# Two of a heavy expert's fourteen down chunks multiplied as plain float32 from the raw weights

## What was changed

Of the heavy expert's seven activation blocks, block 2 and the two down chunks that it serves are handled differently. ScalarE and VectorE skip both chunks, and TensorE reads the raw buffer itself, as plain float32, with one product in place of three. The block's activations are copied to a float32 tile, and its low part is not made. The raw buffer of such a chunk is free only when TensorE has used it. The semaphore counts of the skipped work are added by the neighbouring chunk.

```diff
+WHOLE_BLOCK = 2
+def whole(step):
+    return step.b == HEAVY_JOB and step.chunk.which == "d" and step.chunk.k0 * PART // NC == WHOLE_BLOCK
...
-            sp.wait_ge(lo_ready, number(AT_MOE, back + 1, PER, l))
+            sp.wait_ge(split_used if back >= 0 and is_whole(back, l) else lo_ready, number(AT_MOE, back + 1, PER, l))
...
         def act_hi_moe(act, i, l):
+            if is_whole(i, l):
+                return
             wait_landed_moe(act, i, l)
-            act.wait_ge(split_used, number(AT_MOE, i - SPLIT + 1, PER, l))
+            back = i - SPLIT
+            if back >= 0 and is_whole(back, l):
+                back -= SPLIT
+            act.wait_ge(split_used, number(AT_MOE, back + 1, PER, l))
             for c in range(0, KC, KC // 2):
+                skipped = 2 if c and is_whole(i + 1, l) else 0
                 nc.scalar.activation(whi[i % SPLIT][:, c:c + KC // 2, :], moe_raw(i, l)[:, c:c + KC // 2, :],
-                                     ACT.Copy).then_inc(hi_ready, 1)
+                                     ACT.Copy).then_inc(hi_ready, 1 + skipped)
...
-                        nc.scalar.activation(ahi2[:, p * NC:(p + 1) * NC], h_tp(p), ACT.Copy).then_inc(h_hi, 1)
+                        hi = act_whole[:, :] if p == WHOLE_BLOCK else ahi2[:, p * NC:(p + 1) * NC]
+                        nc.scalar.activation(hi, h_tp(p), ACT.Copy).then_inc(h_hi, 1)
...
         def dve_lo_moe(dve, i, l):
+            if is_whole(i, l):
+                return
...
-            op.then_inc(lo_ready, 1)
+            skipped = 1 if is_whole(i + 1, l) else 0
+            op.then_inc(lo_ready, 1 + skipped)
...
-                        V.tensor_tensor(alo2[:, p * NC:(p + 1) * NC], h_tp(p), ahi2[:, p * NC:(p + 1) * NC],
-                                        ALU.subtract).then_inc(h_lo, 1)
+                        if p == WHOLE_BLOCK:
+                            dve.sem_inc(h_lo, 1)
+                        else:
+                            V.tensor_tensor(alo2[:, p * NC:(p + 1) * NC], h_tp(p), ahi2[:, p * NC:(p + 1) * NC],
+                                            ALU.subtract).then_inc(h_lo, 1)
...
+            def whole_step(i, chunk, j):
+                rows_of, weights = act_whole[:, :], moe_raw(i, j)
+                for c in range(chunk.k):
+                    k = chunk.k0 + c - WHOLE_BLOCK * NC // PART
+                    for h in range(WIDE // NC):
+                        op = mm(acc[:, HEAVY_JOB, h, :], rows_of[:, k * PART:(k + 1) * PART],
+                                weights[:, c * (WIDE // NC) + h, :], start=False, stop=False)
+                op.then_inc(split_used, 1)
...
-                    pe.wait_ge(lo_ready, number(AT_MOE, i + 1, PER, j))
-                    (light_step if b else heavy_step)(i, chunk)
+                    if is_whole(i, j):
+                        wait_landed_moe(pe, i, j)
+                        whole_step(i, chunk, j)
+                    else:
+                        pe.wait_ge(lo_ready, number(AT_MOE, i + 1, PER, j))
+                        (light_step if b else heavy_step)(i, chunk)
```

More of the change, by code:

```diff
@@ L430, in build @@
         moe.close()
+        plain = ExitStack()
+        sb("below_act_whole", [PART, WHOLE_BLOCK * NC], stack=plain)
+        act_whole = sb("act_whole", [PART, NC], stack=plain)
+        plain.close()
         ahead = ExitStack()
@@ L681, in landed, with is_whole @@
             return 16 * (c0 // RAW + i // RAW + 1) + 16 * (per // RAW) * l
+        def is_whole(i, l):
+            return whole((FIRST if first(l) and i < PER else PAIR).steps[i % PER])
         def ring_at(i, l):
```

## The computation

```python
def swiglu(h, wg, wu, wd):
    return (jax.nn.silu(h @ wg) * (h @ wu)) @ wd

def moe_swiglu(h, w_router, wg, wu, wd):
    ...
    top_v, top_i = lax.top_k(logits, TOP_K)          # 2 of 8 experts for each token
    ...
    for e in range(N_EXPERTS):
        y = y + gate[:, e:e + 1].astype(xt.dtype) * swiglu(xt, wg[e], wu[e], wd[e])
```

## Where the time went without the edit

| | before |
|---|---|
| median of 3 runs | 1589.66 us (1588.79 to 1591.21) |
| the profiled execution | 1587.91 us, span 1586.1 us |
| PE (TensorE matmul) busy | 1518.3 us, 96% |
| DVE (VectorE) busy | 1293.6 us, 82% |
| ACT (ScalarE) busy | 1091.3 us, 69% |
| read from HBM | 460.29 MB |
| share of PE in the chain that ended last | 73% |
| mean granted TensorE clock | 0.986 |

### Profiler output for the unedited kernel

How to read it: one execution, slowest core, us unless ns; L and a number is a source line. 1 busy time by engine, 2 the same in 40 slices (tenths; PEclk the granted TensorE clock), 3 DMA queues, 4 the chain that set the end, 5 groups by cost and what they waited for, 6 DMA issues and landing times.

```text
span 1586.1 us, 20833 instructions
## 1 busy us (share of the span) xinstructions
PE 1518.3 (96%) x7379; PEld 1259.1 (79%) x7379; DVE 1293.6 (82%) x1595; ACT 1091.3 (69%) x1435; POOL 117.6 (7%) x242
## 2 busy tenths in 40 slices
PE   6999999999999999699999999999899999999995
PEld 5788788888888888588887788788788787788784
DVE  5686585566545556789999999999999999999998
ACT  3664564645434364278888788888788878788876
POOL 3333431101000010100000000000000000000000
PEclk9999999999999999699999999999999999999998
DMA  9645444535546554369999999999999999999995
GB/s 328 202 157 172 156 158 136 182 115 186 173 146 201 195 179 159 131 240 373 391 398 406 390 378 387 386 407 403 379 387 387 391 409 400 375 387 386 398 409 226
DMA packets 203364, 462.70 MB, mean 292 GB/s; under 512 B 7934, under 2 KB 12428, under 8 KB 203132
## 3 DMA queue, kind: packets, MB, share of 16 engines
q1 hardware_dynamic: 200304, 453.80, 78.3%
q0 software_dynamic: 1904, 5.38, 1.3%
q10 hardware_dynamic: 1052, 2.19, 0.4%
HBM read 460.29 MB, written 1.05 MB: 291 GB/s over the span
## 4 chain that ended last, share of the span: by engine, by line
PE 73%; DVE 11%; DMA 9%; issue 2%; DVEq 2%; ACT 2%; SPq 0%; ACTq 0%
PE ps L2149 8%; PE ps L2151 8%; PE ps L2150 8%; PE ps L2605 7%; PE ps L2607 7%; PE ps L2606 7%; PE ps L2620 6%; DVE wlo_sb L1373 6%; PE ps L2621 6%; DMA raw_sb<-moe_wu 6%; PE ps L2658 2%; DMA raw_sb<-w_in 2%; ACT whi_sb L998 2%; PE ps L2567 1%; DMA raw_sb<-moe_wg 1%
## 5 line engine op out<-in xcount | busy, mean ns | idle before, releaser
L1373 DVE TENSOR_TENSOR wlo_sb<-raw_sb,whi_sb 128x1024 fp32r<-128x1024 f32 x662 | 771.9, 1218 | 37.3 <-ACT whi_sb L998 34.7
L998 ACT ACTIVATE whi_sb<-raw_sb 128x1024 fp32r<-128x1024 f32 x662 | 657.1, 1051 | 153.1 <-PE ps L2607 97.8
L1365 DVE TENSOR_TENSOR wlo_sb<-raw_sb,whi_sb 128x1024 fp32r<-128x1024 f32 (+2 forms) x198 | 230.2, 1204 | 145.6 <-ACT whi_sb L990 144.6
L990 ACT ACTIVATE whi_sb<-raw_sb 128x1024 fp32r<-128x1024 f32 (+2 forms) x198 | 192.3, 1022 | 163.5 <-PE ps L2151 132.1
L2149 PE MATMUL ps<-whi_sb,xlo_sb 128*128 128x512 f32 (+2 forms) x544 | 213.0, 392 | 3.8 <-DVE xlo_sb L1412 3.8
L2151 PE MATMUL ps<-whi_sb,xhi_sb 128*128 128x512 f32 (+2 forms) x544 | 208.7, 384 | 0.0
L2150 PE MATMUL ps<-wlo_sb,xhi_sb 128*128 128x512 f32 (+2 forms) x544 | 208.7, 384 | 0.0
L2605 PE MATMUL ps<-whi_sb,xlo_sb 128*128 128x512 f32 x448 | 181.2, 405 | 4.5 <-DVE wlo_sb L1373 3.8
L2607 PE MATMUL ps<-whi_sb,xhi_sb 128*128 128x512 f32 x448 | 175.4, 392 | 0.0
L2620 PE MATMUL ps<-whi_sb,xhi_sb 128*128 128x512 f32 x448 | 175.1, 391 | 0.0
L2621 PE MATMUL ps<-wlo_sb,xhi_sb 128*128 128x512 f32 x448 | 174.6, 390 | 0.0
(11 more groups left out here) (394 smaller groups left out, 2127.0 us busy)
## 6 DMA issues: line engine op xcount, KB each, us to landing
raw_sb<-moe_wg SPq DMA_DIRECT2D x113, 1024.0 KB, 9.9
raw_sb<-moe_wd SPq DMA_DIRECT2D x112, 1024.0 KB, 10.5
raw_sb<-moe_wu SPq DMA_DIRECT2D x109, 1024.0 KB, 10.6
raw_sb<-w_in SPq DMA_DIRECT2D x40, 1024.0 KB, 5.1
raw_sb<-w_out SPq DMA_DIRECT2D x16, 1024.0 KB, 5.1
raw_sb<-ffn_wg SPq DMA_DIRECT2D x10, 1024.0 KB, 5.1
raw_sb<-ffn_wu SPq DMA_DIRECT2D x10, 1024.0 KB, 5.2
raw_sb<-ffn_wd SPq DMA_DIRECT2D x10, 1024.0 KB, 5.0
```

Of the source, the lines that this page charges most:

```text
L990: nc.scalar.activation(whi[i % SPLIT][:, c:c + k // 2, 0:n], raw[i % RAW][:, c:c + k // 2, 0:n], ACT.Copy).then_inc(hi_ready, 1)
L998: nc.scalar.activation(whi[i % SPLIT][:, c:c + KC // 2, :], moe_raw(i, l)[:, c:c + KC // 2, :], ACT.Copy).then_inc(hi_ready, 1)
L1365: op = V.tensor_tensor(wlo[i % SPLIT][:, c:c + k // 2, 0:n], raw[i % RAW][:, c:c + k // 2, 0:n], whi[i % SPLIT][:, c:c + k // 2, 0:n], ALU ...
L1373: op = V.tensor_tensor(wlo[i % SPLIT][:, c:c + KC // 2, :], moe_raw(i, l)[:, c:c + KC // 2, :], whi[i % SPLIT][:, c:c + KC // 2, :], ALU.s ...
```

## Forecast, written ahead of the run

TensorE was taken to set the pace in the down chunks, with the DMA engines close behind. Of 8.7 us saved on TensorE about half, 4 us, was kept, giving 1585.5 us, range 1579 to 1591.5.

## On the chip

Slower: a run takes 0.72% more time than it did.

The changed kernel takes 1600.8 us (median of 4 runs, 1597.65 to 1602.32) against 1589.22 us for the kernel before, run beside it: a ratio of 1.0072, with a 95% interval of 1.0058 to 1.0086, or 11.4 us more (9.2 to 13.7). The profiled execution has a span of 1600.5 us; before it was 1586.1.

What follows compares the result with a forecast made beforehand.

Steps and rivals of the forecast that it cites:

- The price of a plain float32 matmul: In the down chunks, 0.43 us per 512 columns, four a chunk: 1.72 us in place of 2.81, saving TensorE 8.7 us.
- That the held buffer costs little, with four loads in flight: A whole chunk's raw buffer is held some 4 us longer, until TensorE has used it; expected to cost little.
- The DMA engines as the limit: In gate, up and down chunks, DMA shares of 1.03 to 1.05; loads make 223 us a pair, about what it takes.
- VectorE and ScalarE are not last: In the eight down chunks VectorE saves 19 us and ScalarE 16, but neither is last there.
- The way to a slower kernel: Held buffer pauses loads 2 us at each of eight chunks: 16 us lost less 8.7, about 1597 us; slower by over 0.2% 0.14.

## Looking back

### Why the prediction was wrong

The forecast was 1585.5 us, 4 us faster. The kernel became 11.4 us slower. **The main cause is the held raw buffer: with the kernel before left as it was, and only the reuse of those two buffers put off until TensorE had used the chunk, the time rose by 7.3 us (5.4 to 9.2).** The rest is the plain float32 product, which is longer and not shorter: with these products on weights from another tile, so that no buffer was held, the kernel took 3.5 us more (1.6 to 5.6).

- **The price of a plain float32 matmul: the step that failed first.** The prediction took 0.43 us for 512 columns from two back-to-back records in an early layer, and so 1.72 us a chunk and 8.7 us gained on TensorE. Those two records were one matmul of the code: the trace shows each plain float32 matmul as two. The chunk takes 3.44 us against 2.81 before, so the term is a loss of 5.0 us of TensorE's time. The Trainium skill, on its page "FP8 and Floating Point Precision" under "TensorE Precision Notes", says that true FP32 makes four passes through the array. The trace comes near that: 0.86 us a matmul against 0.234 us for one of float32r, 3.7 times.
- **That the held buffer costs little, with four loads in flight: the step that cost most.** The hold itself was guessed a little short, at some 4 us longer: in the last pair of the trace before, the low parts of the two chunks were done some 5 and 6 us before TensorE had used them, and after the change SyncE waited 6.6 us for each of the eight buffers (52.8 us in all), against 2.3 us for a usual one before (725.6 us over 322). Its effect on the loads was missed. They go out in order, and two such chunks stand two steps apart, among the rounds in which TensorE also picks the token rows of the next experts. In the last pair no load was issued for 8.3 us, then two were, and then none for 6.8 us. Four loads in flight last about 10 us at 2.56 us each, but a new one took 4.9 us to land at the least around these pauses, so four can bridge a pause of about 7.7 us (10 + 2.56 - 4.9, an estimate). The first pause was longer than that, and the two loads issued after it were all that went out before the second. The DMA share fell to 0.53 and 0.33 over 2 us at these places, and over 40 us that hold both pauses the rate was 366 GB/s in place of 409.
- **The DMA engines as the limit: right, and drawn on too little.** The prediction read from DMA shares of 1.03 to 1.05 that a pair takes as long as its loads, and used that only to halve a gain. Where the DMA engines never idle, the time in which a pause leaves them dry is lost. Before and after, the last split waits for the last load, 14.42 us later after the change in the profiled executions, with the same 25.8 us behind it.
- **VectorE and ScalarE are not last: right.** With their eight chunks spared, no buffer held and the three products kept, the time was 1588.55 us against 1588.82 (a ratio of 1.0001, 0.9991 to 1.0012).
- **The way to a slower kernel was the right one.** The prediction named the held buffer, with a pause of 2 us at each of the eight chunks, and 1597 us, and gave all of "slower" 0.14. Its 16 us lost were more than twice the 7.3 us that the held buffer alone cost, and it took off TensorE's gain of 8.7 us, which wasn't there; that its 1597 us came within 4 us of the measured time is luck. Loads that never pause are a reason to weigh such a path more.

How the longer products reach the end without a held buffer is shown only in part. With no buffer held in either, the 28 down loads of the last pair went out over 73.41 us with the plain float32 products and over 71.99 us with three float32r ones, so the raw buffers came free more slowly; and with the plain ones the last split waited for TensorE, not for a load. That a later use of a chunk delays the next splits, and these free the raw buffers later, was argued from the code and not taken apart further.

### What to carry to other kernels

Before freeing an engine, ask who then holds the buffer that it used to free: here VectorE's split was also what returned the raw buffer to the loads, and skipping it handed that duty to TensorE, several us later. Where the DMA engines never idle, the part of a pause in issuing loads that outlasts what is queued is lost time, whatever the other engines gain. And before taking a price per call from a trace, count the records against the calls in the code.

### What the runs showed of the hardware

A plain float32 matmul of 128x512 stands in the trace as two records, 0.43 us apart at a granted clock of 1.00, so that eight records, 3.44 us, are four calls; a float32r matmul of the same shape is one record, and such records are 0.234 us apart. The rate of the loads in a stretch without pauses hardly moved with the load on the other engines: 406 to 409 GB/s over 70 us of down chunks, with VectorE busy for 67 us or for 63.
